# The seam between a chunked scan and the first output pass: another order of loads, copies and splits

**Profiler page.** The page is one execution under the profiler, slowest core; times in us unless marked ns, Lnnn a source line. Parts: engine busy times, 40 slices in busy tenths (PEclk is TensorE's granted clock), DMA queues, the critical chain, the costliest instruction groups (busy, mean ns, idle before and its releaser), DMA issues.

```text
span 2045.7 us, 40325 instructions
## 1 busy us (share of the span) xinstructions
PE 1980.9 (97%) x13942; PEld 1896.1 (93%) x13942; DVE 1175.9 (57%) x2074; ACT 823.9 (40%) x1514; POOL 861.9 (42%) x566
## 2 busy tenths in 40 slices
PE   3999999999999999999999999999989999999998
PEld 2999999999999999998999999999879999999986
DVE  6445544544453445375888888888832557564433
ACT  6444444444433333343666666666620212000011
POOL 5787887888777777461000000000012323323800
PEclk9999999999999999998999999999999999999999
DMA  5232323333321212157657666666764786744132
GB/s 143 65 121 83 111 99 118 96 104 108 103 72 51 82 51 72 57 164 225 209 168 218 196 209 184 213 202 199 246 219 155 256 246 188 264 161 165 52 103 74
DMA packets 343731, 299.49 MB, mean 146 GB/s; under 512 B 19751, under 2 KB 306071, under 8 KB 342609
## 3 DMA queue, kind: packets, MB, share of 16 engines
q1 hardware_dynamic: 269266, 201.14, 32.9%
q10 hardware_dynamic: 74410, 97.68, 13.8%
HBM read 222.50 MB, written 76.49 MB: 146 GB/s over the span
## 4 chain that ended last, share of the span: by engine, by line
PE 49%; DVE 2%; DMA 1%; ACTq 1%; issue 1%; SPq 0%; ACT 0%; DVEq 0%
PE acc L211 32%; PE pm L2075 5%; PE pm L1963 3%; PE pm L1964 1%; PE pm L1961 1%; PE pm L1978 1%; PE pm L1995 1%; PE pm L1943 1%; PE pm L1955 1%; PE pm L1930 1%; DVE ulo L1616 1%; PE pm L2056 1%; ACTq L1164 1%; DMA s_y<-arena 0%; PE pm L1948 0%
## 5 line engine op out<-in xcount | busy, mean ns | idle before, releaser
L211 PE MATMUL acc<-uhi,whi 128*128 128x344 f32 x1560 | 518.4, 332 | 6.0 <-DVE wlo L1492 3.2
L211 PE MATMUL acc<-ulo,whi 128*128 128x344 f32 x1560 | 501.1, 321 | 0.0
L211 PE MATMUL acc<-uhi,wlo 128*128 128x344 f32 x1560 | 500.7, 321 | 0.0
L779 POOL TENSOR_TENSOR blo<-wraw,bhi 128x512 fp32r<-128x512 f32 x240 | 344.5, 1439 | 149.4 <-ACT bhi L883 149.2
L202 POOL TENSOR_SCALAR whi<-raw 128x1024 fp32r<-128x1024 f32 x32 | 42.5, 1329 | 846.8 <-DVE arena L1576 549.4
L211 PEld LDWEIGHTS acc<-uhi,whi 128*128 128x128 f32 x1560 | 296.3, 190 | 19.2 <-issue 15.0
L211 PEld LDWEIGHTS acc<-uhi,wlo 128*128 128x128 f32 x1560 | 295.7, 190 | 5.1 <-issue 4.2
L211 PEld LDWEIGHTS acc<-ulo,whi 128*128 128x128 f32 x1560 | 295.7, 190 | 0.0
L1862 PE MATMUL pm<-slo,bhi 128*128 128x258 f32 x960 | 272.2, 284 | 0.0
L1862 PE MATMUL pm<-shi,bhi 128*128 128x258 f32 x960 | 271.8, 283 | 0.0
L1862 PE MATMUL pm<-shi,blo 128*128 128x258 f32 x960 | 271.7, 283 | 0.0
(11 more groups left out here) (317 smaller groups left out, 4060.1 us busy)
## 6 DMA issues: line engine op xcount, KB each, us to landing
wraw<-in_w_in SPq DMA_DIRECT2D x80, 512.0 KB, 4.7
raw<-in_w_in SPq DMA_DIRECT2D x33, 512.0 KB, 4.3
stage<-s_g SPq DMA_DIRECT2D x32, 516.0 KB, 4.1
arena<-s_cs SPq DMA_DIRECT2D x32, 512.0 KB, 5.6
s_g<-stage ACTq DMA_DIRECT2D x24, 516.0 KB, 2.8
s_xbc<-room ACTq DMA_DIRECT2D x24, 512.0 KB, 2.7
raw<-in_w_mem_kv SPq DMA_DIRECT2D x16, 512.0 KB, 4.0
arena<-s_xbc SPq DMA_DIRECT2D x32, 256.0 KB, 4.7
```

Source lines behind the costliest of these rows:

```text
L211: mm = pe.matmul(out, w[r][:, k, :], a[:, k, c0:c0 + n], start=k == 0 and s == 0, stop=k == KT - 1 and s == 2)
L779: pool.tensor_tensor(slot(blo, j), source_of(b, j), slot(bhi, j).bitcast(F32), ALU.subtract).then_inc(b_split, 1)
```

**Starting point.**

| what | before |
|---|---|
| median of 3 runs | 2051.05 us (2050.63 to 2051.94) |
| profiled execution, its own time | 2047.58 us |
| its span in the trace | 2045.7 us |
| PE busy | 1980.9 us (97%) |
| DVE busy | 1175.9 us (57%) |
| POOL busy | 861.9 us (42%) |
| ACT busy | 823.9 us (40%) |
| DMA | 299.49 MB, mean 146 GB/s |

**Computes.**

```python
proj = u @ w_in                                   # u = rmsnorm(x)
y_a = (silu(cz) * cb * conv_out) @ w_a_out        # short convolution
y, h_new = ssd_scan(xs, dt, a, bm, cm, h0)        # chunks of 128 tokens, 4 groups
y_s = gated_rmsnorm(y + d_skip * xs, sz, ssm_norm_w) @ w_s_out
o = mem_attention(mq, mk, mv)                     # 4 heads of 256, softmax over 256
y_m = (silu(mz) * o) @ w_m_out
merged = sig(g_a) * y_a + sig(g_s) * y_s + sig(g_m) * y_m
x = x + merged @ w_o                              # then a final rmsnorm
```

**Patch.** Five edits. In SyncE's queue the first weight tile, keys and queries of block 1 and the values of block 0 go ahead of the store of the sample row, the loop starts two blocks later, and the third piece of the next pass goes to the start of the second half. GpSimd's first split of the output passes waits for the third low part and not for the last output of the scan. ScalarE copies the first block of the state between the square and the square root. It copies and saves the first attention block ahead of the loads of the next pass, after both small stores. VectorE makes the second low part and the inverse root right behind the last output of the scan.

```diff
--- before.py
+++ after.py
@@ -700,19 +700,25 @@
                 load_gate(0, 0, r)
             sp.wait_ge(S["h_copied"], 4)
             sp.dma_start(O["p_ssm"][0, 0].rearrange("h p n -> (h p) n").rearrange("(t q) n -> q t n", q=P), pso).then_inc(S["h_saved"], 16)
+            load_w(sp, out_tile(0, 1, 0), out_w(0)[:, :, 2 * P:3 * P])
+            load_qk(1, 0)
+            sp.wait_ge(y_stored, 16 * 32 + OPEN)
+            load_att(0, 0)
             sp.wait_ge(S["dec_step"], 5)
             sp.dma_start(s_y[:, SEQ:].rearrange("(t p) b -> p t b", p=P), dec_y).then_inc(S["rows_saved"], 16)
-            sp.wait_ge(y_stored, 16 * 32 + OPEN)
-            sp.wait_ge(S["rows_saved"], 16)
-            load_att(0, 0)
-            sp.wait_ge(S["act_split"], 3)
-            sp.dma_start(piece_buf[2], ACTS[1][:, :, 2 * PC:]).then_inc(act_in[2], 16)
             sp.wait_ge(S["qx_copied"], 1)
             sp.dma_start(s_qd, qrow[0:64, :]).then_inc(S["rows_saved"], 16)
+            load_gate(0, 1, 0)
             sp.wait_ge(S["h_saved"], 16)
             sp.dma_start(mzd, s_mz[:, SEQ:].rearrange("(t p) b -> p t b", p=P)).then_inc(S["qx_in"], 16)
+            sp_tile(0, 1, 1)
+            load_att(1, 0)
             for half in range(2):
-                with sp.Fori(1 - half, 4) as i:
+                if half:
+                    sp.wait_ge(S["act_split"], 3)
+                    sp.wait_ge(S["rows_saved"], 32)
+                    sp.dma_start(piece_buf[2], ACTS[1][:, :, 2 * PC:]).then_inc(act_in[2], 16)
+                with sp.Fori(0 if half else 2, 4) as i:
                     sp_tile(half, i, 0)
                     load_qk(i, half)
                     sp_tile(half, i, 1)
@@ -841,7 +847,7 @@
                 for j in range(3):
                     low_w(kv_tile(i, j))
             low_w(kv_tile(5, 0))
-            pool.wait_ge(gy_ready, NCH * GROUPS + OPEN)
+            pool.wait_ge(S["act_split"], 3)
             split_w(pool, out_tile(0, 0, 1))
             for b in range(PASSES - 1):
                 with pool.Fori(0 if b else 1, 4) as i:
@@ -1081,11 +1087,13 @@
                                    scale=par[:, C_SN + 4 * g + k:C_SN + 4 * g + k + 1]).then_inc(y_out, 1)
                 act.wait_ge(y_out, (n + 1) * 4 + OPEN)
                 act.dma_start(s_y.rearrange("(t p) n -> p t n", p=P)[:, 4 * g:4 * g + 4, bass.ds(c * CH, CH)], yT).then_inc(y_stored, 16)
-            def square_y(n):
+            def square_y(n, between=None):
 
                 act.wait_ge(gy_ready, n + 1 + OPEN)
                 act.wait_ge(y_turned, n + OPEN)
                 act.activation(gyn, gy, ACT.Square, accum_out=ss2).then_inc(rt2_step, 1)
+                if between:
+                    between()
                 act.wait_ge(rt2_step, n * 2 + 1)
                 act.activation(rt2, ss2, ACT.Sqrt, scale=1.0 / 512, bias=epsc[:]).then_inc(rt2_step, 1)
             def norm_y(n):
@@ -1132,11 +1140,11 @@
                 act_group(NCH - 1, g, nxt=g < 2, end=g == GROUPS - 1)
                 if g == GROUPS - 2:
                     high_w(out_tile(0, 0, 0))
-            square_y(NCH * GROUPS - 1)
             def copy_h(n):
                 act.wait_ge(S["h_final"], n + 1)
                 act.activation(pso[:, 4 * n:4 * n + 4, :], pm[(3, 4, 2, 3)[n]][:, :].rearrange("p (a b) -> p a b", b=P), ACT.Copy).then_inc(S["h_copied"], 1)
-            for n in range(3):
+            square_y(NCH * GROUPS - 1, lambda: copy_h(0))
+            for n in range(1, 3):
                 copy_h(n)
             norm_y(NCH * GROUPS - 1)
             copy_h(3)
@@ -1199,11 +1207,11 @@
             exp_scores(0, 0)
             act.wait_ge(S["dec_step"], 3)
             act.activation(dec_rs, dec_ms, ACT.Sqrt).then_inc(S["dec_root"], 1)
+            act.wait_ge(S["rows_saved"], 32)
+            copy_probs(0, 0)
+            save_att(0, 0)
             act.wait_ge(y_stored, 16 * 32 + OPEN)
             load_acts(1)
-            act.wait_ge(S["rows_saved"], 16)
-            copy_probs(0, 0)
-            save_att(0, 0)
             with act.Fori(1, 3) as i:
                 exp_scores(i, 0)
                 copy_probs(i, 0)
@@ -1623,6 +1631,8 @@
             low_weight(out_tile(0, 0, 0))
             low_part(0, 0)
             outputs(NCH - 1, GROUPS - 1)
+            low_part(0, 1)
+            inverse_root(NCH - 1, GROUPS - 1)
             sample_sum(NCH - 1, GROUPS - 2)
             dve.wait_ge(dec_in, 16 * 3)
             dve.tensor_tensor(dec_sq, dec_x, bcast(dec_skip, NB), ALU.mult).then_inc(dec_ready, 1)
@@ -1633,8 +1643,6 @@
             dve.tensor_tensor(dec_y, dec_y, dec_z, ALU.mult).then_inc(dec_ready, 1)
             dve.wait_ge(dec_ready, 6)
             dve.tensor_tensor(dec_sq, dec_y, dec_y, ALU.mult).then_inc(S["dec_sq_done"], 1)
-            inverse_root(NCH - 1, GROUPS - 1)
-            low_part(0, 1)
             def merge(b, i, r, last=False, parts=range(NP)):
 
                 t = out_tile(b, i, r)
```

**After the run.** Run time went down by 0.68%.

The changed kernel takes 2037.56 us (median of 6 runs, 2033.38 to 2044.60) against 2051.49 us before (6 runs): ratio 0.9932, 95% interval 0.9913 to 0.9952. The prediction was 2040.0 us, range 2037.0 to 2044.5.

What follows compares the result with a forecast made beforehand. TensorE was taken as the limit, held up by others. Waits of 6.05 us and slow products of 3.92 us make 9.97 us; about 1 us from earlier idles gives 11 us: 2040.0 us, range 2037.0 to 2044.5.

Steps and rivals of the forecast that it cites:

- these waits: Before the first value products and second score products: TensorE waits 2.03 and 4.02 us for loads; the change takes 6.05 us.
- the slow products: Value and second score products take 5.40 us each, against 3.43 and 3.45 later; continuous work saves 3.92 us.
- two reasons: Both loads queued behind the sample row's store; that store took 7.68 us beside the next pass's two big loads.
- The moved computing: Earlier state copy and low part before the attention products: about 1 us gained.
- the early idles: TensorE idles of 1.43 and 0.84 us in the earlier stretches from 1460 us; about half counted as gain.
- the collision: At the softmax scaling: GpSimd's split now falls beside VectorE's scaling; no separate size given.
- Nothing came back later: After the moved loads: they have tens of microseconds before their use, so no later loss was expected.
- the way to slower: Moved 2.8 MB compete with following weights, probabilities copied late; 6 us stalls in two or three blocks, 2056 us; slower 0.03.

**Why the prediction was right.**

**The main cause.** In the kernel before, TensorE waited 2.03 us for the load of the first attention block's values and gates (one count for both; the gates land last) and 4.02 us for the keys of the second block. Both loads stood in SyncE's queue behind the small store of the sample row. That store was issued at 1494.78 us and took 7.68 us, because 2.8 MB of loads for the next pass, issued by ScalarE, moved beside it: with these moved away, and SyncE's queue as before, it took 2.98 us. The keys stood further back: behind the store's landing (1502.46 us) SyncE's queue spent another 9.5 us on the loads and the small store ahead of them (chain of waits before):

```profile
1511.95 4.62 DMA arena<-s_kt
```

The prediction put 6.05 us on these waits and 3.92 us on the slow products behind them, 9.97 us. That is what the runs showed: with the moved loads alone, and all computing left in its old order, both waits were gone and the seam from the scan's last products to the second weight tile became 9.96 us shorter (50.77 to 40.81 us) and the kernel took 2039.71 us against 2048.96 us, ratio 0.9956 (0.9939 to 0.9973).

**Queue order or company.** The prediction named two reasons without weighing them: the loads' place in the queue behind the store, and the 2.8 MB beside it. With only SyncE's queue reordered the seam was 8.06 us shorter: the loads were in time, but the two small stores (the sample row's and one of 32 KB) still took 6.9 and 7.5 us beside the 2.8 MB, and the copy of the probabilities, which waits for them, held TensorE up for 1.66 us. With only the 2.8 MB moved it was 5.19 us shorter: the first store took 2.98 us, the second, beside a load of 1.4 MB in its own queue, 7.57 us, and TensorE idled 2.82 us before the values. That run also made the copy wait for the second store, which the kernel before does not, so its idle is in part that wait's; by an estimate from its rows TensorE would otherwise have waited some 3.4 us for the keys. Either move takes away more than half of the loss, and only both take all of it.

**The slow products belong to the waits.** The prediction counted 3.92 us for products that took 5.40 us at a lower granted clock (0.86 over 20 us) against 3.43 and 3.45 us later. Narrower windows of the trace of before (stretch, its length, busy us of PE, PEld, DVE, ACT and POOL, granted clock, DMA share, GB/s) show the clock at its lower level, 0.50 or 1.2 of 2.4 GHz, within both groups:

```profile
1508.00:1510.00 2.00, 2.00 (x4) 0.90 (x3) 0.00 (x0) 0.00 (x0) 0.00 (x0) 0.50 1.07 388
1518.00:1520.00 2.00, 2.00 (x7) 1.54 (x6) 0.00 (x0) 0.00 (x0) 1.30 (x2) 0.50 0.95 356
```

Over each whole group it is 0.68, and 5.40 us at 0.68 are 3.67 us at the full clock. The value products took 3.67 us, at a clock of 1.00, behind the 1.66 us of idle in the run with SyncE's queue alone. So the clock accounts for the slowness, and the loads that moved at that moment do not. In the changed kernel the clock of that stretch is 1.00 and they take 3.43 and 3.45 us. Over the runs, such products were slow after idles of 2.03, 2.82, 4.02 and 8.62 us, and not after 0.57 and 1.66 us.

**The moved computing: right in kind, too large.** The prediction gave it about 1 us of the early idles. Up to the turning of the probabilities it gave 0.46 us (21.58 to 21.12 us into the seam), and in a second trace of the whole change 0.24 us; over the moved loads alone the whole change's seam is 0.42 and 0.20 us shorter. The idles for the state copy (1.31 us) and for the second low part (0.84 us) went, but 0.31 us came before the first score products, 0.32 us before the third piece, for the third low part, and 0.95 us before the turning. The step that was mis-sized is the collision that the prediction named and did not price: GpSimd's split stretches VectorE's softmax scaling, for which the turning waits, from 1.22 to 2.93 us. The change did not remove a collision, it moved one. In the kernel before, the same split stood beside an addition for the sample row, which is ahead of the second low part and took 2.41 us against 0.29 in the changed kernel (timelines of GpSimd and VectorE before):

```profile
1477.72 2.35 POOL L204 TENSOR_TENSOR wlo<-raw,whi 128x1024 fp32r<-128x1024 f32 x1
...
1477.81 2.41 DVE L1631 TENSOR_TENSOR arena<-arena 128x128 f32<-128x128 f32 x1
```

Moving that split was still right beside the other moves: with it as early as before, and all else changed, the seam was 41.72 us against 40.39 and 40.61 us, since it then holds up the second low part and the norm.

**Without the moved loads the moved computing gains nothing.** Alone it made the seam 1.48 us longer, ratio 1.0001 (0.9988 to 1.0014): the wait for the values and gates shrank to 0.57 us and that for the keys grew to 8.62 us, because TensorE wanted the keys 3.7 us sooner, while they were asked for only 1.5 us sooner and took 6.97 us to land instead of 4.62.

**Nothing came back later.** From the second tile to the long unbroken run of products in the last pass the changed kernel took 1842.43 - 1509.56 = 332.87 us, before 1854.83 - 1522.09 = 332.74 us. The moved 2.8 MB were in time, and the way to slower that the prediction priced at 2056 us (the moved loads stalling two or three later blocks) did not show.

**The sum.** 11 us were forecast; the seam gave 10.38 and 10.16 us in two traces of the whole change. The medians differ by 13.9 and 12.1 us. What lies beyond the seam is not attributed: ahead of the seam, where nothing is changed, executions differ by up to 3.6 us, and behind the second tile by up to 5.2 us. So the prediction's mechanism is confirmed by the seam, and 2 to 3.5 us of the gain in the medians are not part of what it explained.

**What to carry to other kernels.**

SyncE's queue issued its loads in program order and stood 7.2 us for the small store alone, so a load behind a wait for a late result is as late as that result: put first what the bottleneck needs next, and last what only another queue or a far stage needs. A small store on which a queue or an engine waits should not share its moment with bulk loads that have tens of microseconds to spare. When one of two waits in a row is shortened, look at the next: unless its load also lands sooner by as much, time is lost there. And an idle behind which the matrix engine runs at its lower clock costs more than its length: here 2.03 us of idle cost another 1.97 us.

**What the runs showed of the hardware.**

A small store of 64 KB in short rows landed in 2.98 us with little beside it and in 5.40, 6.9 and 7.68 us beside 2.8 MB of loads from another engine's queue; one of 32 KB in 2.7 and in 7.5 us.

GpSimd and VectorE hold each other up in whole instructions. Beside GpSimd's subtraction (1486.54 us, 2.42 us long) VectorE's scaling began at 1487.12 us and ended at 1490.05 us, 1.09 us after that subtraction's end, against 1.22 us for all of it alone; in two more runs with the split at this place it ended 1.08 and 1.09 us after it. In the other order, VectorE's low part in progress until 1479.72 us, GpSimd's subtraction took 5.00 us from 1476.93 us, against 2.35 us in the kernel before, and the one-column operation that VectorE began at 1479.89 us ended at 1481.94 us, 0.01 us after it. The Trainium skill, page "SBUF — State Buffer", section "Who interferes with whom", says that the port pair which the two engines share is an exclusive lock, and that a VectorE instruction with two inputs in SBUF contends with a GpSimd instruction that reads it. These rows agree.
